# Router logits added up block by block during the output projection, in a hybrid attention and mixture-of-experts layer on one core

## Chip, cores, metric

The kernel runs on 1 core of a Trainium2 chip. The time is device microseconds of one launch; of several runs the median counts. Lower is better.

## What is computed

One transformer layer over 512 tokens of width 2048: a norm, one projection into three kinds of attention (differential, forgetting, and sparse), `w_out` with a residual, then a norm and a mixture of 64 experts in 8 groups, then a last norm. The part that matters here, cut from the reference:

```python
x = x + mix @ w_out[l]                 # 512 x 2048
h = rms_norm(x, ln2[l])
g_prob = softmax(h @ wg + bg)          # 8 groups
g_p, g_idx = top_k(g_prob, 1)
e_logits = h @ we + be                 # 64 experts
e_in = the 8 logits of the token's group
e_val, e_loc = top_k(e_in, 2)
weight = g_p * softmax(e_val)
# y = sum over the two experts: weight * (silu(h @ w_gate[e]) * (h @ w_up[e])) @ w_down[e]
x = rms_norm(x + y, ln_f)
```

All 64 experts are read from memory, gate, up and down each as one chunk of 2 MB; together 402 MB.

## The kernel before

**Stages.** Tiles of the input projection and the attention steps interleave up to about 820 us. Then the rest of the output projection: `w_out` in columns m = 0 to 3 of T = 512 each, rows in pieces c of 512. The pieces c = 1 lie inside the attention; the others, three per m, run as j = 0, 1, 2, each as 4 token tiles t of 12 products 128x128x512 (`out_products`, L1112; three because each value is split into a high and a low part). The sum of round m, tile t, stands in a PSUM bank `S[:, t // 2, t % 2]`; VectorE adds it to the residual `x_sb` (L2087, `wo_added`), ScalarE squares and sums it (L1695), SP stores the columns of m to `x2_dram` (`store_x2`, L757). Each weight piece is loaded by SP into a ring of three (L762), rounded by ScalarE (L1465) and split by GpSimd (L852).

**Router.** After the last product, TensorE turns the residual, 4 blocks of 4 transposes per token tile, columns taken with a stride of 16 (`turn_tile`, L1165); ScalarE copies each block to `hT` (L1685); `add_logits(t)` (L1203) makes 16 products with the router weights `rw_sb`, 72 columns wide, that VectorE has multiplied by ln2 (L2092). A product in full fp32 appears as two matmul records. With the logits and the reciprocal root (`rstd`) VectorE picks groups (L2106 onwards); `idx_ready` lets GpSimd gather the rows of group 0 from `x2_dram` (L865). TensorE picks rows for the experts (`pick_half`, L1285), and then does `gate_up` (L1363, L1364), `turn_hidden` (L1373), `down_product` (L1388) and `spread_result` (L1334) expert by expert.

**Loads.** SP's program is one queue in order. Expert chunks 0 and 1 are issued during the projection; then `store_x2(2)`, a wait for the last product, `store_x2(3)` and chunks 2 to 5 (`load_chunk`, L734). Chunk 8 waits for `x2_stored`, `x2_transposed` and `row2_sum`; then SP waits for the gathered rows (`xg_in[0]`) and loads chunk 6 in two halves (`second_gate`, L792); chunk 7 waits for `logits_ready`, since its place is under `hT`. Chunks 9 to 12 come in quarters (L747), each as the expert before has used a quarter; from 13 on each waits for its slot's user (`chunk_used`). There are 8 slots and the one place of chunk 6.

Of the kernel before, what the change touches and what calls it, by code (L numbers as in the profile page):

```python
# [37 lines left out]
N_GROUPS = 8  # L38
# [33 lines left out]
N_SMALLS = 12  # L72
# [19 lines left out]
RING = 3  # L92
# [259 lines left out]
def hybrid_block_moe_kernel(nc, x_in, ln1, w_in, diff_lambda, diff_subln, fox_bf, cmp_pos_k, cmp_w1_k,  # L352
# [3 lines left out]
    with ExitStack() as ctx:  # L356
# [6 lines left out]
        def sem(name):  # L363
            return ctx.enter_context(nc.semaphore(name))
# [15 lines left out]
        def region(at, *shape, memory=arena):  # L380
# [3 lines left out]
            if len(shape) == 1:  # L384
# [7 lines left out]
        hT = region(HT0, KT, T)  # L392
# [28 lines left out]
        chunk = [region(a, D_EXPERT * KT) for a in (AT0 + 12 * KB, AT0 + 28 * KB, AT0 + 44 * KB, X0, X0 + 16 * KB, RING0,  # L421
                                                            HT0 + 16 * KB, MIX0 + 16 * KB)]
# [63 lines left out]
        ln2_sb = tiny(KT)  # L486
        ss4 = tiny(NT)
# [115 lines left out]
        x2_stored, x2_transposed, x2_copied = sem("x2_stored"), sem("x2_transposed"), sem("x2_copied")  # L603
        logits_ready, g_max, g_exped, e_diff, e_exped = (sem("logits_ready"), sem("g_max"), sem("g_exped"),
# [52 lines left out]
        def _(sp):  # L657
# [12 lines left out]
                (ln2_sb, ln2[0].rearrange("(p k) -> p k", k=KT)),  # L670
            ]
# [87 lines left out]
            for n in range(ALL_TILES, ALL_WEIGHTS):  # L759
# [22 lines left out]
            for n in range(2, SLOTS):  # L782
                load_chunk(n)
            sp.wait_ge(x2_stored, 16 * NT)
            sp.wait_ge(x2_transposed, 4 * NT)
# [7 lines left out]
            sp.wait_ge(logits_ready, 1)  # L793
            load_chunk(SLOTS + len(ONCE))
# [50 lines left out]
        def _(pool):  # L845
# [51 lines left out]
            pool.wait_ge(x2_transposed, 4 * NT)  # L897
# [11 lines left out]
        def _(pe):  # L909
# [244 lines left out]
            turn_banks = (PT[:, 0, :], PT[:, 1, :], Oflat, S[:, 0, 0, :])  # L1154

            def turn_tile(t):

                for j in range(4):
                    g = 4 * t + j
                    if g >= 4:  # L1160
                        pe.wait_ge(x2_copied, g - 3)
                    if j == 0:
                        pe.wait_ge(wo_added, NT * (NT - 1) + t + 1)
                    for i in range(4):
                        ins = nc.tensor.transpose(turn_banks[j][:, i * P:(i + 1) * P], x_sb[:, t, 4 * j + i:D:KT], ident)  # L1165
                    ins.then_inc(x2_transposed, 1)
# [10 lines left out]
            for m in range(NT):  # L1177
                for j in range(3):
# [16 lines left out]
                    if j < 2:  # L1195
                        ins.then_inc(projected, 1)


            R = N_GROUPS + E_ALL
            def add_logits(t):  # L1200
                pe.wait_ge(x2_copied, 4 * t + 4)
                for k in range(KT):
                    ins = mm(PJ[:, t * R:(t + 1) * R], hT[:, k, t * P:(t + 1) * P], rw_sb[:, k, :],  # L1203
                             start=k == 0, stop=k == KT - 1)
                return ins

            pe.wait_ge(rw_ready, 1)
            turn_tile(0)
            for t in range(1, NT):
                turn_tile(t)  # L1210
                add_logits(t - 1)
            add_logits(NT - 1).then_inc(logits_ready, 1)
# [24 lines left out]
            def keep_busy(n):  # L1237

                for k in range(n):
                    mm(Oflat[:, 0:P], hT[:, k % (KT // 2), 0:P], ident, start=True, stop=True)  # L1240
# [209 lines left out]
        def _(act):  # L1450
# [229 lines left out]
            turn_banks = (PT[:, 0, :], PT[:, 1, :], Oflat, S[:, 0, 0, :])  # L1680

            def turn_copy(g):
                t, j = divmod(g, 4)
                act.wait_ge(x2_transposed, g + 1)
                fn(hT[:, 4 * j:4 * j + 4, t * P:(t + 1) * P], turn_banks[j].rearrange("p (a b) -> p a b", a=4), ACT.Copy)\  # L1685
                    .then_inc(x2_copied, 1)

            for m in range(NT):
                for t in range(NT):
# [7 lines left out]
                    if m == NT - 1 and t == NT - 2:  # L1697
                        for g in range(4):
                            turn_copy(g)
                for n in range(ALL_TILES + NT + 3 * m + 2, ALL_TILES + NT + 3 * m + 5):  # L1700
                    round_after(n)
            for g in range(4, 4 * NT):
                turn_copy(g)
                if g == 4 + NT:
                    for t in range(NT):
                        root(ss[:, t:t + 1], NT + 2 + t)
# [92 lines left out]
        def _(dve):  # L1799
# [565 lines left out]
```

## Time and profile before

| | us |
|---|---|
| median of 3 runs | 1950.96 (1949.98 to 1952.01) |
| profiled execution, span | 1948.3 |
| TensorE busy | 1871.1 (96%) |
| VectorE, ScalarE, GpSimd busy | 702.2, 585.3, 245.5 |
| DMA moved | 505.95 MB, mean 260 GB/s |

The profile gives for 40 slices of 48.7 us the busy share of each engine in tenths, the clock granted to TensorE, the share of the 16 DMA engines and what they moved. The chain of work that ended last is to 79% TensorE and 18% DMA. Other views are taken of stretches: sums per stretch, timelines of an engine, the instructions of a line.

### The profile page before, as it was taken

How to read it: one execution, taken by the hardware profiler on the slowest of the kernel's cores; microseconds unless marked ns; L12 is line 12 of the kernel's file. 1: busy time of each engine (PE TensorE's matmuls, PEld its weight loads, DVE VectorE, ACT ScalarE, POOL GpSimd, SP SyncE). 2: the span in 40 equal slices, each digit the busy share in tenths (PEclk: the TensorE clock that was granted, in tenths of full speed). 3: DMA queues.
4: the chain of work that ended last, by engine and by line, in shares of the span. 5: the costliest groups of instructions: out<-in, count | busy, mean ns of one | idle time of the engine just before them, and what ended most of it. 6: DMA issues, size and time to landing. Idle time of an engine off the chain costs nothing.

```text
span 1948.3 us, 28600 instructions
## 1 busy us (share of the span) xinstructions
PE 1871.1 (96%) x11936; PEld 1351.5 (69%) x11936; DVE 702.2 (36%) x1773; ACT 585.3 (30%) x1212; POOL 245.5 (13%) x208
## 2 busy tenths in 40 slices
PE   6999999999999999999999999989999899999996
PEld 5887777777777777788986656556565565655663
DVE  4331223333766668701142232322323123232322
ACT  5323333333543444422312231313213131121322
POOL 2433343333000000144100000000000000000000
PEclk9999999999999999999999999999999999999998
DMA  9553233233222231146499999999999999999994
GB/s 280 142 149 113 71 82 87 65 77 86 53 68 44 56 125 70 44 144 206 191 369 411 428 427 427 426 426 428 426 427 429 426 428 426 427 427 427 427 427 197
DMA packets 177393, 505.95 MB, mean 260 GB/s; under 512 B 52834, under 2 KB 136162, under 8 KB 151146
## 3 DMA queue, kind: packets, MB, share of 16 engines
q1 hardware_dynamic: 174954, 495.66, 66.4%
q0 software_dynamic: 2304, 8.39, 1.1%
q8 instruction: 97, 1.59, 0.3%
q14 instruction: 38, 0.31, 0.0%
HBM read 495.88 MB, written 16.53 MB: 263 GB/s over the span
## 4 chain that ended last, share of the span: by engine, by line
PE 79%; DMA 18%; ACT 1%; DVE 1%; issue 0%; SPq 0%; POOL 0%; POOLq 0%; ACTq 0%; DVEq 0%
PE banks L955 26%; PE banks L1363 12%; DMA at_region<-in_w_up 10%; PE banks L1112 9%; DMA x_region<-in_w_up 8%; PE banks L1388 7%; PE banks L1285 6%; PE banks L1364 3%; PE banks L1092 3%; PE banks L1064 2%; PE banks L1042 2%; PE banks L1334 2%; PE banks L1004 1%; PE banks L1203 1%; PE banks L1049 1%; PE banks L1373 1%
## 5 line engine op out<-in xcount | busy, mean ns | idle before, releaser
L955 PE MATMUL banks<-ht_rounded,ring_rounded 128*128 128x512 f32 x1056 | 359.3, 394 | 0.7 <-ACT at_region L1526 0.7
L955 PEld LDWEIGHTS banks<-ht_rounded,ring_rounded 128*128 128x128 f32 x1056 | 195.2, 188 | 53.5 <-issue 13.8
L1363 PE MATMUL banks<-at_region,ht_region 128*64 128x256 f32 x800 | 185.5, 392 | 13.3 <-DMA at_region<-in_w_up 13.3
L852 POOL TENSOR_TENSOR ring_rounded<-ring_region,at_rounded 128x512 fp32r<-128x512 f32 (+1 forms) x92 | 116.0, 1292 | 509.4 <-ACT at_rounded L1465 509.4
L1364 PE MATMUL banks<-at_region,ht_region 128*64 128x256 f32 x768 | 180.1, 395 | 0.0
L2257 DVE SCALAR_TENSOR_TENSOR at_rounded<-banks,small,ring_rounded 128x512 fp32r<-128x512 f32 x128 | 96.0, 750 | 208.4 <-ACT ring_rounded L1751 207.5
L1363 PEld LDWEIGHTS banks<-at_region,ht_region 128*64 128x64 f32 x800 | 112.1, 142 | 74.4 <-issue 27.7
L2250 DVE COPY consts<-banks 128x128 f32<-128x128 f32 x64 | 18.6, 291 | 397.9 <-PE banks L1373 397.9
L1751 ACT ACTIVATE ring_rounded<-banks,small 128x512 fp32r<-128x512 f32 x128 | 88.0, 688 | 240.1 <-PE banks L1388 240.1
L955 PE MATMUL banks<-ht_rounded,at_rounded 128*128 128x512 f32 x352 | 142.7, 405 | 1.0 <-ACT at_region L1518 0.7
L1741 ACT ACTIVATE ring_region<-banks,consts 64x256 f32<-64x256 f32 x64 | 30.1, 470 | 368.7 <-PE banks L1364 368.5
L955 PE MATMUL banks<-mix_rounded,at_rounded 128*128 128x512 f32 x352 | 137.6, 391 | 0.0
L955 PE MATMUL banks<-mix_rounded,ring_rounded 128*128 128x512 f32 x352 | 137.5, 391 | 0.0
L852 POOL TENSOR_TENSOR ring_rounded<-ring_region,ring_rounded 128x512 fp32r<-128x512 f32 x88 | 111.2, 1296 | 199.2 <-ACT ring_rounded L1465 199.2
L1112 PE MATMUL banks<-ring_rounded,ht_rounded 128*128 128x512 f32 x384 | 129.9, 392 | 0.0
L1285 PEld LDWEIGHTS banks<-ring_region,mix_region 128*128 128x128 f32 x512 | 116.7, 306 | 15.8 <-issue 12.2
L1285 PE MATMUL banks<-ring_region,mix_region 128*128 128x256 f32 x512 | 125.0, 399 | 0.0
L1363 PE MATMUL banks<-x_region,ht_region 128*64 128x256 f32 x480 | 107.9, 384 | 8.1 <-DMA x_region<-in_w_up 7.2
L1364 PE MATMUL banks<-x_region,ht_region 128*64 128x256 f32 x512 | 115.5, 384 | 0.0
L882 POOL DMA_INDIRECT out<-mix_region,g_idx x8 | 8.1, 1007 | 837.3 <-DVE mix_region L2267 837.3
L1364 PEld LDWEIGHTS banks<-at_region,ht_region 128*64 128x64 f32 x768 | 108.6, 143 | 0.0
L1363 PEld LDWEIGHTS banks<-x_region,ht_region 128*64 128x64 f32 x480 | 65.9, 138 | 45.6 <-issue 18.6
(300 smaller groups left out, 3473.7 us busy)
## 6 DMA issues: line engine op xcount, KB each, us to landing
at_region<-in_w_gate SPq DMA_DIRECT2D x24, 2048.0 KB, 29.8
at_region<-in_w_up SPq DMA_DIRECT2D x23, 2048.0 KB, 28.2
at_region<-in_w_down SPq DMA_DIRECT2D x22, 2048.0 KB, 24.4
ring_region<-in_w_in SPq DMA_DIRECT2D x36, 1024.0 KB, 6.0
x_region<-in_w_down SPq DMA_DIRECT2D x17, 2048.0 KB, 27.4
x_region<-in_w_up SPq DMA_DIRECT2D x15, 2048.0 KB, 30.0
x_region<-in_w_gate SPq DMA_DIRECT2D x14, 2048.0 KB, 30.2
ring_region<-in_w_gate SPq DMA_DIRECT2D x9, 2048.0 KB, 33.1
```

Source lines behind the costliest of these rows:

```text
L852: ins = nc.gpsimd.tensor_tensor(w_low[n % RING][:, ks, 0:width], ring[n % RING][:, ks, 0:width], w_high[n % 2][:, ks, 0:width].bitcast(F32 ...
L955: ins = mm(out, w[:, k, 0:width], h[:, k, :], start=k == 0 and i == 0, stop=k == KT - 1 and i == 2)
L1042: ins = mm(S[:, par, half, 0:W], q[pr][rows, cols], keys[kind == "win"][rows, 0:W], start=True, stop=True)
L1064: ins = nc.tensor.transpose(PT[:, half, kb * P:(kb + 1) * P], probs[:, n % 2, half, kb * P:(kb + 1) * P], ident)
L1092: ins = mm(o, v[:, kb, cols], pT[:, half, j * P:(j + 1) * P], start=kind == "fox" and kb == 0, stop=part != "slc" and kb == qb)
L1112: ins = mm(out, a[:, 4 * c + i, t * P:(t + 1) * P], b[:, i, :], start=first and i == 0 and k == 0, stop=last and i == 3 and k == 2)
L1285: mm(place[turn[j]][:, 0:HALF], rows[:, j, :], slots, start=True, stop=True).then_inc(picked, 1)
L1363: mm(place[0:CAP, 0:D_EXPERT], x, gate[j], start=j == 0, stop=j == KT - 1)
L1364: ins = mm(place[CAP:2 * CAP, 0:D_EXPERT], x, up[j], start=j == 0, stop=j == KT - 1)
L1388: ins = mm(PT[side * CAP:(side + 1) * CAP, m, :], hidT[:, j, :], down[:, j, (2 * side + m) * T:(2 * side + m + 1) * T], start=j == 0, stop ...
L1751: fn(y_high[:, m, :], PT[:, m, :], ACT.Copy, scale=own_weight[e8 % 2]).then_inc(y_a, 1)
L2257: v.scalar_tensor_tensor(y_low[:, m, :], PT[:, m, :], own_weight[e8 % 2], y_high[:, m, :].bitcast(F32), ALU.mult, ALU.subtract).then_inc(y ...
```

## The change

The logits are summed over m instead of over a whole turned residual. `turn_block(m, t)` turns 4 contiguous pieces of 128 columns of one block (m, t); `add_logits(m, t)` adds 4 products of it to the logits in `PJ`. In round m >= 1, the blocks of m - 1 are turned between the tiles of piece j = 0 and added between the tiles of j = 1. In the last round blocks (3,0) to (3,2) are turned and (3,0), (3,1) added between the tiles of j = 2 or right behind; block (3,3) follows with VectorE copying it. The turned blocks lie in four buffers of 2 KB per partition in place of `hT`. They share room with one chunk's slot (at 44 KB of the last region), which trades places with the slot in `hT`'s region: chunk 5 now goes to `hT`'s region and chunk 7, still waiting for `logits_ready`, to the buffers' place; it is issued ahead of chunk 8. The router weights are laid out in rows `(k p)`, one piece earlier; ln2 is loaded a second time in that order, as a thirteenth small table at the start of the kernel. ScalarE loads the table for its square root at the start of round 3.

```diff
-N_SMALLS = 12
+N_SMALLS = 13
+                (ln2_runs, ln2[0].rearrange("(k p) -> p k", p=P)),
...
-                if n == ALL_TILES + NT + RING + 1:
+                if n == ALL_TILES + NT + RING:
                     sp.wait_ge(out_done, OUTS[ALL_STEPS])
...
-                            sp.dma_start(dst, src[0].rearrange("(p k) n -> p k n", k=KT)).then_inc(rw_in, 16)
+                            sp.dma_start(dst, src[0].rearrange("(k p) n -> p k n", p=P)).then_inc(rw_in, 16)
+                if n == ALL_TILES + NT + RING + 1:
                     load_chunk(0)
...
             for n in range(2, SLOTS):
                 load_chunk(n)
+            sp.wait_ge(logits_ready, 1)
+            load_chunk(SLOTS + len(ONCE))
             sp.wait_ge(x2_stored, 16 * NT)
...
-            sp.wait_ge(logits_ready, 1)
-            load_chunk(SLOTS + len(ONCE))
...
+            turn_banks = (PT[:, 0, :], PT[:, 1, :], Oflat)
+            def turn_block(m, t):
+                block = NT * m + t
+                pe.wait_ge(wo_added, block + 1)
+                if block >= len(turn_banks):
+                    pe.wait_ge(x2_copied, block - len(turn_banks) + 1)
+                for i in range(4):
+                    ins = nc.tensor.transpose(turn_banks[block % len(turn_banks)][:, i * P:(i + 1) * P],
+                                              x_sb[:, t, m * T + i * P:m * T + (i + 1) * P], ident)
+                ins.then_inc(x2_transposed, 1)
+            def add_logits(m, t):
+                block = NT * m + t
+                if block == 0:
+                    pe.wait_ge(rw_ready, 1)
+                if block == NT * NT - 1:
+                    pe.wait_ge(x2_copied_v, 1)
+                else:
+                    pe.wait_ge(x2_copied, block + 1)
+                for i in range(4):
+                    ins = mm(PJ[:, t * R:(t + 1) * R], x2_turned[t][:, i, :], rw_sb[:, 4 * m + i, :],
+                             start=block == 0 and i == 0, stop=block == NT * NT - 1 and i == 3)
...
-                    if j < 2:
-                        ins.then_inc(projected, 1)
+                        if j < 2 and t == NT - 1:
+                            ins.then_inc(projected, 1)
+                        if j == 0 and m >= 1:
+                            turn_block(m - 1, t)
+                        if j == 1 and m >= 1:
+                            add_logits(m - 1, t)
+                        if j == 2 and m == NT - 1 and t >= 1:
+                            turn_block(m, t - 1)
+                            if t >= 2:
+                                add_logits(m, t - 2)
+            turn_block(NT - 1, NT - 1)
+            add_logits(NT - 1, NT - 2)
+            add_logits(NT - 1, NT - 1)
...
 # ScalarE, per round
+                    if n == ALL_TILES + NT + 3 * m + 2:
+                        for t in range(NT):
+                            turn_copy(m, t)
...
 # VectorE
             for m in range(NT):
-                if m == NT - 2:
-                    dve.wait_ge(rw_in, 32)
-                    v.tensor_tensor(rw_sb, rw_sb, bcast(ln2_sb, 2, N_GROUPS + E_ALL), ALU.mult).then_inc(rw_ready, 1)
                 for t in range(NT):
                     add_out(m, t)
+                if m == 0:
+                    dve.wait_ge(rw_in, 32)
+                    v.tensor_tensor(rw_sb, rw_sb, bcast(ln2_runs, 2, N_GROUPS + E_ALL), ALU.mult).then_inc(rw_ready, 1)
+            dve.wait_ge(x2_transposed, NT * NT)
+            dve.wait_ge(logits_added, NT * (NT - 1))
+            v.tensor_copy(x2_turned[NT - 1], (PT[:, 0, :], PT[:, 1, :], Oflat)[(NT * NT - 1) % 3].rearrange("p (a b) -> p a b", a=4)).then_inc(x2_copied_v, 1)
```

## Rows read from the trace of the kernel before

**Rows 1.** The page: GB/s moved in 40 equal slices of 48.7 us each.

```profile
GB/s 280 142 149 113 71 82 87 65 77 86 53 68 44 56 125 70 44 144 206 191 369 411 428 427 427 426 426 428 426 427 429 426 428 426 427 427 427 427 427 197
```

**Rows 2.** Stretches: length, PE, PEld, DVE, ACT, POOL busy, clock, DMA share, GB/s.

```profile
822.00:950.00 128.00, 128.00 (x566) 106.01 (x565) 17.88 (x23) 30.94 (x43) 53.64 (x42) 1.00 0.42 136
...
980.00:988.00 8.00, 7.86 (x64) 7.63 (x64) 4.37 (x14) 1.63 (x4) 0.20 (x1) 1.00 0.62 204
...
994.00:1002.00 8.00, 8.00 (x94) 8.00 (x92) 3.63 (x14) 1.85 (x3) 0.00 (x0) 1.00 0.87 322
...
1050.00:1055.00 5.00, 5.00 (x36) 2.54 (x34) 0.97 (x4) 0.47 (x1) 0.00 (x0) 1.00 0.78 288
...
1100.00:1900.00 800.00, 763.94 (x5388) 491.39 (x5388) 223.42 (x496) 189.16 (x351) 14.47 (x19) 0.99 1.01 427
```

**Rows 3.** Timeline of SP's queue, 950 to 1055 us: start, duration, line, target<-source.

```profile
951.69 0.37 SPq L757 DMA_DIRECT2D x_scratch<-mix_region  x1
...
984.15 0.33 SPq L792 DMA_DIRECT2D mix_region<-in_w_up  x1
...
1051.75 0.33 SPq L734 DMA_DIRECT2D at_region<-in_w_down  x1
```

**Rows 4.** Timeline of TensorE at the end of the projection.

```profile
950.49 0.40 PE L1112 MATMUL banks<-at_rounded,x_rounded 128*128 128x512 f32 x1
950.73 3.78 PE L1165 MATMUL banks<-consts,mix_region 128*128 128x128 f32 x32
```

**Rows 5.** Timelines of VectorE and ScalarE, 950 to 973 us; idle time before in brackets.

```profile
950.93 0.69 DVE L2087 TENSOR_TENSOR mix_region<-mix_region,banks 128x512 f32<-128x512 f32 x1 [2.05 <-PE banks L1112]
951.53 0.15 DVE L2097 TENSOR_REDUCE small<-small 128x1 f32<-128x4 f32 x1
...
972.44 0.19 DVE L2106 TENSOR_TENSOR at_region<-banks,small 128x32 f32<-128x32 f32 x1 [11.29 <-PE banks L1203]
...
951.37 2.06 ACT L1685 ACTIVATE ht_region<-banks 128x512 f32<-128x512 f32 x4 [1.74 <-PE banks L1165]
```

**Rows 6.** Chain that ended last, 950.5 to 973 us: start, us, what.

```profile
950.89 3.62 PE banks L1165 x32
954.50 3.53 PE banks L1203 x32
```

**Rows 7.** Timeline of TensorE where small instructions meet wide ones.

```profile
504.33 0.60 PE L1064 MATMUL banks<-consts,at_region 128*128 128x128 f32 x4
504.76 0.39 PE L1085 MATMUL banks<-at_region 128*128 128x128 f32 x2
...
753.95 0.50 PE L1112 MATMUL banks<-at_rounded,ht_rounded 128*128 128x512 f32 x1
754.29 0.40 PE L1112 MATMUL banks<-ring_rounded,ht_rounded 128*128 128x512 f32 x1
```

**Rows 8.** Kernel start: timelines of five engines; last, the packets of 32 to 34 us.

```profile
28.47 4.32 SPq L699 DMA_DIRECT2D small<-in_cmp_pos_v  x1
...
36.86 0.71 DVE L1832 TENSOR_TENSOR lam_tmp<-lam_sb 128x128 f32<-128x128 f32 x1 [4.12 <-DMA small<-in_ln]
...
39.21 0.82 PE L977 MATMUL banks<-consts,tab_sb 33*20 33x384 f32 x2
...
53.88 1.92 ACT L1465 ACTIVATE ring_rounded<-ring_region 128x2048 fp32r<-128x2048 f32 x1 [1.51 <-DMA ring_region<-in_w_in]
...
55.87 5.03 POOL L852 TENSOR_TENSOR ring_rounded<-ring_region,ring_rounded 128x512 fp32r<-128x512 f32 x4 [9.04 <-ACT ring_rounded L1465]
...
DMA packets 2383, 0.04 MB, mean 18 GB/s; under 512 B 2382, under 2 KB 2382, under 8 KB 2382
```

**Rows 9.** The first gather (timeline); the seven others (line L874) and their landing.

```profile
978.76 1.17 POOL L865 DMA_INDIRECT mix_region<-x_scratch,idx_i  x1 [42.53 <-issue]
...
L874 POOL DMA_INDIRECT mix_region<-x_scratch,g_idx x7: 1018/1046/1051, 1021.2 to 1750.6; - x7
...
DMA to landing us min/median/max: 10.3/11.6/13.4
```

More of the change, by code:

```diff
@@ L419, in hybrid_block_moe_kernel @@
         w1 = [region(AT0 + (16 + 16 * j) * KB, KT, CMP_HIDDEN) for j in range(2)]
-        chunk = [region(a, D_EXPERT * KT) for a in (AT0 + 12 * KB, AT0 + 28 * KB, AT0 + 44 * KB, X0, X0 + 16 * KB, RING0,
-                                                            HT0 + 16 * KB, MIX0 + 16 * KB)]
+        chunk = [region(a, D_EXPERT * KT) for a in (AT0 + 12 * KB, AT0 + 28 * KB, X0, X0 + 16 * KB, RING0,
+                                                            HT0 + 16 * KB, AT0 + 44 * KB, MIX0 + 16 * KB)]
+        x2_turned = [region(a, 4, P) for a in (AT0 + 44 * KB, AT0 + 46 * KB, AT0 + 56 * KB, AT0 + 58 * KB)]
         xT = region(HT0, 2, KT, HALF)
@@ L486, in hybrid_block_moe_kernel @@
         ln2_sb = tiny(KT)
+        ln2_runs = tiny(KT)
         ss4 = tiny(NT)
@@ L1152, in _ @@
             diff_banks = (PT[:, 0, :], PT[:, 1, :], PJ[:], Oflat)
[L1154 to L1166, printed above, removed]
+            R = N_GROUPS + E_ALL
+            turn_banks = (PT[:, 0, :], PT[:, 1, :], Oflat)
[19 more added lines that the diff above has]
+                             start=block == 0 and i == 0, stop=block == NT * NT - 1 and i == 3)
+                ins.then_inc(logits_ready if block == NT * NT - 1 else logits_added, 1)
             pe.wait_ge(diff_ready, 1)
@@ L1194, in _ @@
                             ins.then_inc(wo_ready, 1)
-                    if j < 2:
-                        ins.then_inc(projected, 1)
[L1199 to L1212, printed above, removed]
+                        if j < 2 and t == NT - 1:
[11 more added lines that the diff above has]
+            add_logits(NT - 1, NT - 1)
             def place_rows(c):
@@ L1239, in keep_busy @@
                 for k in range(n):
-                    mm(Oflat[:, 0:P], hT[:, k % (KT // 2), 0:P], ident, start=True, stop=True)
+                    mm(Oflat[:, 0:P], ident, ident, start=True, stop=True)
             keep_busy(8)
@@ L1678, in _, with turn_copy @@
                 round_after(n)
[L1680 to L1685, printed above, removed]
+            turn_banks = (PT[:, 0, :], PT[:, 1, :], Oflat)
+            def turn_copy(m, t):
+                block = NT * m + t
+                act.wait_ge(x2_transposed, block + 1)
+                if m >= 1:
+                    act.wait_ge(logits_added, block - NT + 1)
+                fn(x2_turned[t], turn_banks[block % len(turn_banks)].rearrange("p (a b) -> p a b", a=4), ACT.Copy)\
                     .then_inc(x2_copied, 1)
             for m in range(NT):
+                if m == NT - 1:
+                    fn(warm, ident[:, 0:1], ACT.Sqrt)
                 for t in range(NT):
@@ L1696, in _ @@
                         .then_inc(row2_sum, 1)
-                    if m == NT - 1 and t == NT - 2:
-                        for g in range(4):
-                            turn_copy(g)
+                    if m == NT - 1 and t < NT - 1:
+                        turn_copy(m, t)
+                if m == NT - 1:
+                    break
                 for n in range(ALL_TILES + NT + 3 * m + 2, ALL_TILES + NT + 3 * m + 5):
                     round_after(n)
[L1702 to L1706, printed above, removed]
+                    if n == ALL_TILES + NT + 3 * m + 2:
+                        for t in range(NT):
+                            turn_copy(m, t)
+            for t in range(NT):
+                root(ss[:, t:t + 1], NT + 2 + t)
             act.wait_ge(g_max, 1)
```

6 lines of the change are left out of this document (3 added, 3 removed).

## The prediction

> **What bounds the kernel now.** I read the slices first. TensorE is busy nearly throughout, so its line doesn't say what bounds. The line of the bytes does: little until slice 20, then 426 to 429 GB/s slice after slice [rows 1]. From 1100 to 1900 us the mean is 427 GB/s at a busy share of 1.01 [rows 2]: the expert weights come as fast as they can, and no TensorE work in there counts. So the end is set by when this stream starts, by the bytes (the same in both kernels), and by what it loses before 1100.
>
> The stream can't start before the last w_out product: store_x2(3) and the chunks behind it in SP's program wait for it. SP issues the store at 951.69 [rows 3], 1.2 us after the last wide product of L1112 starts at 950.49 [rows 4], and the chunks right behind it.
>
> Before that, TensorE is the bound: from 822 to 950 us it is busy for 128.00 of 128.00 us while the DMAs are at 0.42 [rows 2]. A wide product takes 0.23 us to the next start, at its end too (950.49 to 950.73 [rows 4]); a record's own 0.40 overlaps with the next, so I price by starts. There is no gap for other work.
>
> **The losses of the stream that can be won back.** Against 427 GB/s [rows 2]: 980 to 988 at 204 GB/s loses 8 x (1 - 204/427) = 4.2 us; 994 to 1002 at 322 loses 2.0; 1050 to 1055 at 288 loses 1.6. Sum 7.8. In the first, SP had nothing to issue: it waited for the gathered rows until 984.15 [rows 3]. In the second it waited for gate_up of expert 0, quarter by quarter; in the third for expert 5 (down load issued at 1051.75 [rows 3]). Counted by busy share instead (0.62, 0.87, 0.78) it is 3.0 + 1.0 + 1.1 = 5.2 us: slow packets may not come back. The start-up loss (951 to 958) comes in both kernels.
>
> **What the change moves ahead of that point.** 64 transposes and 64 logit matmuls (128 records, two each, L1203) run after the last wide product, in one row until 972.3: this is 21.5 us of TensorE, from 950.9 to 972.44, where VectorE's first routing step starts [rows 4, 5]. The change puts them between the wide products. Before the last wide product now lie 12 blocks of m = 0 to 2 and blocks (3,0) and (3,1) as transposes: 14 x 4 = 56; and 12 + 1 = 13 blocks of logits: 52 matmuls, 104 records. Blocks (3,2) and (3,3) stay behind it.
> - Transposes: 32 in 3.62 us, 0.113 each [rows 6]; 56 are 6.3 us.
> - Logits: 32 records in 3.53 us, 0.110 each [rows 6]; 104 are 11.5 us.
> - Going back to wide products: the first wide one after small ones starts at 753.95 and its successor at 754.29, 0.34 where 0.23 is usual; and the transposes at 504.33 to 504.76 cost their 0.108 each all the same [rows 7]. So 0.11 us per return. Returns: 12 for transposes (first piece), 12 for logits (second piece), 2 in the last piece: 26 x 0.11 = 2.8 us. Bounds 0 and 2.8; I take it whole, since the row is of this very pattern.
>
> Delay of the last wide product: 6.3 + 11.5 + 2.8 = 20.6 us. Nothing hides it.
>
> At this place a rule of the Trainium skill speaks against my last term: "TensorE: Matmul & The Clock Gate", section "Step-by-step: what each phase is for", says that the next tile's weights load while the present matmul runs. By it each block's first load vanishes under the wide product ahead, for 3 us less and no return cost. The rows at 504.33 and 753.95 show no gain on entry and 0.11 lost on return, so this case's trace doesn't agree, and the sum stays; the case is a rival below.
>
> **Waits that the change adds.** ScalarE copies four blocks (0.60 each, 2.1 for four [rows 5]) behind the first rounding of each round. The next rounding there waits for TensorE's first piece anyway and comes some 1.1 us later (last transposes and last copy); GpSimd's split behind it takes 5.0 [rows 8], 1.9 + 5.0 + 1.1 = 8.0, against 10.9 us (48 x 0.23 less a little) of the second piece. TensorE's waits for x2_copied and wo_added lie one tile product (2.7 us) or more behind their cause, the adds being 0.69 us [rows 5]. Cost nothing; without the 2.9 us of cover it would be 1 us per round. The router weights' two loads are issued one piece sooner, right behind a ring load and a whole piece (some 11 us) before the next; VectorE's multiply by ln2 moves from round 2 to the end of round 0, where its next add is a whole round away. Nothing.
>
> **The start of the kernel.** ln2_runs is a thirteenth small load, 2048 elements of 4 bytes, like cmp_pos_k and cmp_pos_v. SP's issue of pos_v stands for 4.32 us behind pos_k; from 32 to 34 us 2382 short packets pass, which is 1.7 us for 2048 [rows 8]. So one more costs 1.7 to 4.3 us. Two consumers: smalls_in now ends at 36.8 (VectorE waits 4.12 for it), TensorE wants it at 39.21, so 2.4 us are free; and the ring load of tile 3, behind the w1 loads, whose rounding starts at 53.88 on its landing; its split ends at 60.9 [rows 8] and TensorE wants it after two tiles and a turn from 40.0, near 62.5: 1.6 us free. With 1.7 us hardly anything happens, with 4.3 it costs 2.7. I take 0.5, by the packets, since the loads here are bound by them. TensorE carries it to 950.
>
> **Sum on the DMA path.** +20.6 + 0.5 - 7.5 = +13.6 us. I take 7.5 of 7.8 back, since with six gathers in it the stretch from 1100 to 1900 still has 427 GB/s.
>
> **Is it really won back?** For that TensorE must not be later than the stream. After the last wide product at T (before: 950.7): transposes (3,2) 0.46, logits (3,1) 0.88, transposes (3,3) 0.46, logits (3,2) 0.88 with VectorE's copy of (3,3) beside them, logits (3,3) 0.88, and 0.3 for hand-overs: logits at T + 3.9. But VectorE makes the copy ahead of the four sums of squares (two steps of 0.15 [rows 5] and their links each), ending near T + 2.7; then come the sums, 1.0, ScalarE's roots and the reciprocal, 0.7: rstd at about T + 4.4. Before it was T + 21.7. So routing starts 20.6 + 0.5 + 4.4 - 21.7 = +3.8 us later. The gather (issued at 978.76, on hand at 984.15, 5.4 us, with the queue almost dry [rows 3, 9]) now meets some four queued chunks; the seven others, under full load, took 10.3 to 13.4, median 11.6 [rows 9]: +6.2. TensorE's expert work starts +10 us, and expert 5's release, which issued the stalled load, with it. The stream at that place is at +13.6 + (nothing left to win): 3.6 us later than TensorE. So the queue holds work all the time, and all three losses go. The queue's depth agrees: from T + 1, 1 MB of x2, six chunks of 2.1 MB and the gather are 14.7 MB, 34 us; quarters are wanted from about 32 us on, with 2 MB of second_gate between.
>
> The profiled execution has a span of 1948.3 us; the median of the runs is 1950.96, 2.7 more. 1948.3 + 13.6 = 1961.9 as span, **1964.5 us** as median.
>
> **Rivals.**
> - Forecast, as worked out: 1964.5, with bounds: without the return cost and the start +17.8 - 7.8 = +10 (1961); with 2.7 at the start, 5.2 won back and 21 of delay +18.3 (1969.3). Chance 0.74.
> - TensorE becomes late instead of the stream: the gather stays behind the queued chunks for their whole 24 us, not 12. Then TensorE is at +3.8 + 24 - 5.4 = +22.4, the queue runs dry as at 1051, and the end goes with TensorE: about 1973. Against it: the seven gathers under full load. Chance 0.09.
> - Small instructions cost between wide ones only their columns: 0.227 x 128/512 = 0.057 per transpose and 0.032 per logit record, 3.2 + 3.3 = 6.5 us of delay, and with 0.5 and 7.5 the time is 1950.5, no change. Or, milder, only the first of each of 27 blocks costs nothing, and the return neither: 17.8 - 3.0 + 0.5 - 7.5 = +7.8, 1958.8. The page of the Trainium skill named above would give this milder form. For both: TensorE's load line is busy 106 of 128 us, not all [rows 2]. Against: [rows 7]. Chance 0.07 for the mild, 0.05 for the full form.
> - Faster: the 160 small instructions vanish under the wide products, in the 17% where no weights load. Price: delay 0, routing 17 us earlier, 7.5 us of idle queue gone: 1943. It decides for faster only once the delay is under about 4 us, 0.025 per instruction, a quarter of any row. Chance 0.03.
> - The change doesn't take effect as said: the last block's chain behind T could stay as long as now if the copies ran late. Then the delay adds to both paths: 1968 to 1972, chance 0.02.
>
> **Numbers.** Range 1958 to 1970: the forecast with its bounds, and the mild form of the third. A measurement of this kernel can tell about 0.2%, 3.9 us, from no change. Slower by more: 0.92; within: 0.05; faster: 0.03.
>
> **What would show each step.** The last L1112 product near 971 to 972; 0.34 at each return; SP's x2 store and chunks 20 to 21 us later; routing's first VectorE step near 976; the gather landing in 10 to 13 us; 427 GB/s from then on with no dip at 980, 994 or 1050; the last load 13 us later. Wrong if the last wide product moves by less than 15 us, if a dip stays, or if the projections at 62 us wait for their split by over 1 us.

## The result, and the profile after

The changed kernel takes 1962.94 us (median of four, 1960.01 to 1963.49) against 1950.53 beside it (1949.98 to 1952.01): ratio 1.0058, interval 1.0046 to 1.0070, 12.4 us slower. The profiled execution has a span (first to last instruction) of 1961.0 us, 12.7 more than before's 1948.3.

The page first: bytes moved in 40 slices of 49.0 us. Slice 20, which begins at 980 us, now has 419 where [rows 1] has 369, and the one ahead of it 102 where there was 191.

```profile
GB/s 270 146 150 113 73 79 86 65 84 78 65 55 44 76 129 45 44 142 170 102 419 427 427 426 427 427 428 426 427 427 428 425 428 426 428 427 426 426 427 199
```

Stretches of the changed kernel, columns as in [rows 2]:

```profile
822.00:950.00 128.00, 128.00 (x624) 106.88 (x622) 17.03 (x21) 38.02 (x53) 53.68 (x43) 1.00 0.41 136
...
979.00:992.00 13.00, 9.58 (x81) 9.38 (x80) 6.27 (x26) 0.43 (x2) 1.43 (x2) 0.87 1.01 429
992.00:1002.00 10.00, 9.24 (x35) 8.33 (x36) 3.46 (x8) 3.79 (x8) 0.00 (x0) 0.83 1.00 426
1002.00:1014.00 12.00, 12.00 (x137) 12.00 (x138) 6.10 (x19) 1.97 (x3) 0.00 (x0) 1.00 1.00 414
1014.00:1050.00 36.00, 35.57 (x253) 22.85 (x250) 8.30 (x21) 6.92 (x12) 1.20 (x2) 1.00 1.02 418
...
1060.00:1068.00 8.00, 8.00 (x56) 3.98 (x54) 2.50 (x7) 1.84 (x3) 0.00 (x0) 1.00 1.01 428
1100.00:1900.00 800.00, 763.40 (x5328) 492.81 (x5326) 225.18 (x498) 191.12 (x355) 14.41 (x19) 0.98 1.01 427
```

The three dips of [rows 2] (204, 322 and 288 GB/s) are gone. The projection is still TensorE's for 128.00 of 128.00 us, with 58 more records in it. One thing is new: the granted clock, 1.00 in the stretches of [rows 2] up to 1055, is 0.87 and 0.83 on average in the two stretches from 979 to 1002.

SP's queue: store, first chunk, load behind the gather, first quarter, and the down load that expert 5 releases.

```profile
971.86 0.37 SPq L760 DMA_DIRECT2D x_scratch<-mix_region  x1
972.27 0.51 SPq L737 DMA_DIRECT2D x_region<-in_w_gate  x1
...
992.64 0.33 SPq L798 DMA_DIRECT2D mix_region<-in_w_up  x1
...
1004.74 0.33 SPq L750 DMA_DIRECT2D at_region<-in_w_up  x1
...
1061.55 0.33 SPq L737 DMA_DIRECT2D x_region<-in_w_down  x1
```

Against [rows 3] the store is 20.2 us later, the load behind the gather 8.5, expert 5's release 9.8. The end follows neither of the last two: +20.2 for the start of the stream, less 7.5 won back in it, is the +12.7. Not all of the 20.2 is the change's doing. The last wait of TensorE ahead of the rest of the projection is some 130 us earlier (first line before, second after):

```profile
817.29 1.09 PE L1092 MATMUL banks<-at_region 128*64 128x128 f32 x16 [0.83 <-ACT at_region L1600]
818.50 1.09 PE L1096 MATMUL banks<-at_region 128*64 128x128 f32 x16 [0.83 <-ACT at_region L1613]
```

The changed kernel is 1.2 us late already there. From this mark to the start of the last wide product it is 133.20 us before and 152.17 after: the blocks delay it by 19.0 us.

The chain of waits of the changed kernel, 940 to 1003 us (start, us, what), shows what the blocks cost and what stands behind the last wide product:

```profile
943.20 0.44 PE banks L1168 x4
943.63 2.77 PE banks L1116 x12
946.40 0.84 PE banks L1181 x8
947.25 2.81 PE banks L1116 x12
...
958.23 5.54 PE banks L1116 x24
...
967.40 0.85 PE banks L1181 x8
968.25 2.82 PE banks L1116 x12
971.07 0.44 PE banks L1168 x4
...
972.82 0.69 DVE at_region L2115
...
981.33 11.30 DMA mix_region<-x_scratch,idx_i
992.76 9.12 PE banks L1298 x32
```

24 wide products with one return in them take 5.54; less some 0.09 for the return that is 0.227 each, 2.72 for twelve. So a block of transposes costs 0.44 + 2.77 - 2.72 = 0.49 and a block of logits 0.84 + 2.81 - 2.72 = 0.93: 14 x 0.49 + 13 x 0.93 = 19.0 us, the same as between the marks.

### The profile page after: what moved, and what is told of

Read it like the earlier page. It is cut to its first block, busy times and chain, and to the rows that moved or that the text cites. A ratio compares the mean times of both kernels' runs of the same rounds, so it can differ in the third digit from the quotient of the medians.

```text
span 1961.0 us, 28624 instructions
## 1 busy us (share of the span) xinstructions
PE 1879.4 (96%) x11936; PEld 1354.3 (69%) x11936; DVE 704.1 (36%) x1774; ACT 585.3 (30%) x1212; POOL 245.4 (13%) x208
## 4 chain that ended last, share of the span: by engine, by line
PE 77%; DMA 19%; ACT 1%; DVE 1%; issue 1%; SPq 0%; POOL 0%; POOLq 0%; ACTq 0%; DVEq 0%
PE banks L959 25%; PE banks L1376 11%; DMA at_region<-in_w_up 10%; PE banks L1116 9%; DMA ring_region<-in_w_up 9%; PE banks L1401 7%; PE banks L1298 6%; PE banks L1377 3%; PE banks L1096 3%; PE banks L1068 2%; PE banks L1046 2%; PE banks L1347 2%; PE banks L1008 1%; PE banks L1053 1%; PE banks L1181 1%; DMA mix_region<-x_scratch,idx_i 1%
## 5 line engine op out<-in xcount | busy, mean ns | idle before, releaser
L1377 PE MATMUL banks<-at_region,ht_region 128*64 128x256 f32 x800 | 187.3, 395 | 0.0
L1376 PE MATMUL banks<-at_region,ht_region 128*64 128x256 f32 x736 | 166.2, 385 | 11.3 <-DMA at_region<-in_w_up 11.3
L1376 PEld LDWEIGHTS banks<-at_region,ht_region 128*64 128x64 f32 x736 | 101.2, 139 | 50.7 <-issue 22.7
L1376 PE MATMUL banks<-x_region,ht_region 128*64 128x256 f32 x512 | 118.6, 392 | 12.4 <-DMA ring_region<-in_w_up 12.4
L1377 PE MATMUL banks<-x_region,ht_region 128*64 128x256 f32 x512 | 113.5, 380 | 0.0
L1377 PEld LDWEIGHTS banks<-at_region,ht_region 128*64 128x64 f32 x800 | 112.8, 143 | 0.0
L1376 PEld LDWEIGHTS banks<-x_region,ht_region 128*64 128x64 f32 x512 | 71.1, 141 | 49.8 <-issue 21.0
```

Source lines behind the costliest of these rows:

```text
L1376: mm(place[0:CAP, 0:D_EXPERT], x, gate[j], start=j == 0, stop=j == KT - 1)
L1377: ins = mm(place[CAP:2 * CAP, 0:D_EXPERT], x, up[j], start=j == 0, stop=j == KT - 1)
```

## The experiments

I take three marks from every trace: W, the start of the last wide w_out product; R, SP's issue of the load that expert 5's gate_up releases; E, the span. The question is whether W or R sets E. A ratio is against the kernel before as it ran beside that kernel; beside `wide`, `wide8` and `before8` its median was 1949.76.

```
kernel        W        gather: issue, us to SP's next load   R         E        median   ratio [interval]
before        950.49   978.76   5.4                          1051.75   1948.3   1950.5
after         970.67   981.33  11.3                          1061.55   1961.0   1962.94  1.0058 [1.0046, 1.0070]
more_before   977.09   987.75  10.9                          1068.30   1967.5   1968.61  1.0094 [1.0076, 1.0111]
late2         972.98   985.50  11.5                          1066.79   1963.2   1963.36  1.0065 [1.0048, 1.0082]
late10        969.73   989.40  11.0                          1070.01   1965.2   1968.91  1.0099 [1.0082, 1.0116]
kept_busy     971.85   982.51  11.3                          1061.13   1962.3   1962.46  1.0060 [1.0044, 1.0077]
behind        951.29   980.34   9.6                          1057.25   1953.7   1956.36  1.0032 [1.0019, 1.0045]
behind7       951.63   980.69   4.6                          1053.66   1950.3   1951.63  1.0005 [0.9996, 1.0015]
half          962.54   981.25  11.9                          1062.96   1959.7   1959.06  1.0044 [1.0030, 1.0059]
small13       953.10   981.40   5.4                          1054.37   1949.1   1950.85  (one run)
wide          951.30   980.66   4.3                          1054.96   1948.7   1950.63  1.0008 [0.9999, 1.0017]
wide8         951.05   980.41   4.2                          1053.41   1949.3   1952.47  1.0012 [1.0003, 1.0021]
before8       952.57   980.87   4.2                          1053.83   1952.0   1952.5   1.0010 [1.0000, 1.0019]
```

**Does the end follow the last wide product?** more_before is the changed kernel with thirty more 128-column products ahead of it, read by nobody:

```diff
                         if j == 1 and m >= 1:
                             add_logits(m - 1, t)
+                            if t == NT - 1:
+                                for k in range(10):
+                                    mm(Oflat[:, 0:P], ident, ident, start=True, stop=True)
```

> The changed kernel with 10 idle-target products (20 matmul records) more at the end of the second piece of rounds 1 to 3, which nothing reads: TensorE gets 3 x 2.4 = 7.3 us more ahead of the last wide product. Theory 'stream' (the end is the start of the weight stream plus its bytes, no idle queue left to win): the last wide product and SP's next store 7.3 us later, and the whole 7.3 us in the time, about 1970.2. Rival 'swallowed' (the stream still has idle queue after 980 that takes up a delay, as it did with 7.8 of 20 us in the step from the kernel before): at most half of it shows, 1966 or less.

W is 6.4 us later than in after, E 6.5 and the median 5.7. From the mark near 818 us to W it is 158.77 us, 6.6 more than in after: the thirty cost 0.22 each, not the 0.24 that I had put in, but what they cost came through whole. There is no slack ahead of W, and nothing under the wide products for it to vanish in.

**And does it not follow what comes behind?** The same products behind W and ahead of the last block of logits, 10 and 42 of them:

```diff
             turn_block(NT - 1, NT - 1)
             add_logits(NT - 1, NT - 2)
+            for k in range(10):            # late10: 42
+                mm(Oflat[:, 0:P], ident, ident, start=True, stop=True)
             add_logits(NT - 1, NT - 1)
```

> The changed kernel with 10 products nobody reads (2.4 us of TensorE) between the logits of blocks (3,2) and (3,3), behind the last wide product: routing, gather and expert work come 2.4 us later, the stream starts as before. Theory 'stream': TensorE is 2.9 us ahead of the stream (expert 5's release +9.8 us against +12.7 for the end), so this costs 0 to 0.3 us. Rival 'TensorE's chain' (gather and first experts set the end): +2.4 us, 1965.3.

> As late2, with 42 products (10.1 us). Theory 'stream': the slack of 2.9 us is used up, the queue runs dry where expert 5's release issues a load (near 1070 us) and perhaps where expert 0's quarters are wanted; the time grows by 10.1 - 2.9 = 7.2 us, to about 1970. Rival 'TensorE's chain': +10.1, 1973. Rival 'stream has more room' (quarters and slots never bind): under 4 us.

late2 delays the gather by 4.2 and R by 5.2 us in its profile, in which W too is 2.3 later, though nothing was put ahead of it; the median rises by 0.4. late10 delays R by 8.5 and costs 6.0, a little less than expected. A dip is back just there (stretch of late10):

```profile
1068.00:1074.00 6.00, 6.00 (x44) 2.94 (x40) 0.97 (x4) 1.16 (x2) 0.00 (x0) 1.00 0.82 298
```

So two paths lead to E, and the later one sets it. Where no dip shows, E - W is 990.3 (after), 990.4 (more_before), 990.2 (late2) and 990.45 (kept_busy). Where one does, E - R is 896.5 (before), 896.5 (behind), 896.6 (behind7), 896.7 (half); late2, where both are due at once, has 896.4, and late10 and small13 are somewhat under it with 895.2 and 894.7. In after the stream is due at 970.7 + 990.3 = 1961.0, TensorE's path at 1061.55 + 896.5 = 1958.1: 2.9 us of slack behind W, none ahead of it. The 2.9 is good to some 2 us only: small13 does what before does, with R 101.3 us behind W in both, and its E - R is 1.8 lower, so that four kernels agree to 0.3 is in part luck.

**Is the lower clock part of the price?** TensorE waits 4.18 us for the gather, and the 32 picks behind it take 9.12 us. kept_busy fills this wait:

```diff
             place_slots(0)
-            keep_busy(6)
+            keep_busy(22)
```

> The changed kernel with 22 instead of 6 products nobody reads behind place_slots, so TensorE works on while it waits for the first gather. In the changed kernel it idles 4.2 us there, its granted clock is 0.83 from 992 to 1002 us, and 32 picks take 9.1 us where they took 7.4 to 7.8. Expected: clock 1.00 there, picks 7.5 to 7.8 us, expert 0 some 1.3 us earlier. Theory 'stream': the time stays (within 0.5 us of the changed kernel). Rival 'TensorE's chain': 1.3 us faster, 1961.6.

TensorE in kept_busy at the same place:

```profile
990.83 2.51 PE L1253 MATMUL banks<-consts 128*128 128x128 f32 x21
993.96 7.51 PE L1298 MATMUL banks<-ring_region,mix_region 128*128 128x256 f32 x32 [0.62 <-DMA mix_region<-x_scratch,idx_i]
```

The clock from 990 to 1000 is 1.00 (0.83 in after), the picks take 7.51, and R comes 0.4 us earlier though W came 1.2 later. The time is the same within what can be told, -0.5 us. The slower clock is real, but lies in the slack.

**Is it the place of the work or what comes with it?** behind has the changed kernel's buffers, copies and small tables, with all sixteen blocks after the last wide product:

```diff
-                        if j == 0 and m >= 1:
-                            turn_block(m - 1, t)
-                        if j == 1 and m >= 1:
-                            add_logits(m - 1, t)
-                        if j == 2 and m == NT - 1 and t >= 1:
-                            turn_block(m, t - 1)
-                            if t >= 2:
-                                add_logits(m, t - 2)
...
+            for b in range(NT * NT):
+                turn_block(*divmod(b, NT))
+                if b >= 2:
+                    add_logits(*divmod(b - 2, NT))
```

The copies move behind ScalarE's roots, and VectorE's sums go ahead of its copy. behind7 also moves chunk 7's load (load_chunk(SLOTS + len(ONCE))) behind the gather.

> The changed kernel's buffers, slots and loads, but all 16 blocks turned and added behind the last wide product (and the sums of squares ahead of VectorE's copy). Nothing delays the stream: last wide product near 950.5 to 951.5. Routing starts 21.5 to 23 us behind it, as in the kernel before. Chunk 7 is now asked for at logits_ready, ahead of the first gather, so the queue is one chunk (4.9 us) fuller when the gather comes. Theory 'two paths' (the end is the later of the stream and of TensorE's chain through the gather; in the kernel before, TensorE's chain set it at expert 5): the gather takes 9 to 11 us instead of 5.4, the chain and the end come 4 to 6 us later than in the kernel before: 1954.5 to 1956.5. Rival 'idle queue' (only the idle time of the queue counts, and here 4.2 us of it at 980 are gone): 1944 to 1947.

> As behind, but chunk 7 is loaded behind the halves of chunk 6, so after the gather, as in the kernel before. Theory 'two paths': the gather lands in 5 to 6 us again and the time is that of the kernel before, 1950 to 1952. It then shows that the small buffers, the thirteenth small table, the slots and the order of the router weights cost nothing. Rival 'buffers or small table cost': over 1953.

behind7 is 1.1 us slower than before (interval 0.9996 to 1.0015, that is -0.8 to +2.9 us): buffers, hand-overs, the order of the blocks and the thirteenth table together cost about that, 3 us at most. behind is 5.8 us slower, less than half of after's 12.4, with W at 951.29. In it chunk 7 goes ahead of the gather; the gather then takes 9.6 us, and TensorE stands waiting for it (first fence), while the queue runs dry a little later (second):

```profile
990.07 7.49 PE L1293 MATMUL banks<-ring_region,mix_region 128*128 128x256 f32 x32 [2.48 <-DMA mix_region<-x_scratch,idx_i]
```

```profile
990.00:1000.00 10.00, 9.93 (x64) 9.73 (x66) 5.71 (x11) 3.80 (x8) 0.00 (x0) 1.00 0.59 211
1000.00:1010.00 10.00, 10.00 (x112) 10.00 (x110) 3.85 (x16) 1.97 (x3) 0.00 (x0) 1.00 0.80 287
```

This tells what binds in the kernel before: not the stream's start, which in behind is 0.8 us from where it was, but TensorE's path behind W. The gather is issued 1.6 us later and takes 4.2 more, R comes 5.5 later, and the median rises by 5.8. In before itself the gather is not on this path. It has landed at 984.15, and TensorE goes on with products that nobody reads (`keep_busy`) until 984.55; only then come the picks (line below, under "What does an empty queue cost?").

**Half of it.** half has the blocks of m = 0 and 1 inside the projection and those of m = 2 and 3 behind it:

```diff
-                        if j == 0 and m >= 1:
+                        if j == 0 and 1 <= m < NT - 1:
                             turn_block(m - 1, t)
-                        if j == 1 and m >= 1:
+                        if j == 1 and 1 <= m < NT - 1:
                             add_logits(m - 1, t)
```

> Blocks of columns 0 and 1 are turned and added between the wide products, as in the changed kernel, those of columns 2 and 3 behind the last one. Delay of the last wide product 8 x (0.49 + 0.94) = 11.4 us (14 and 13 blocks gave 19.0 to 20.2). Stream path: 11.4 - 7.8 = +3.6. TensorE's chain: routing where it was or 1 us later, but the gather now comes with four chunks queued and takes 10 to 11.5 us: +6 to +7.5. Theory 'two paths': the later one counts, 1956.5 to 1958.5. Rival 'by dose' (time in proportion to the delay, 12.4 x 11.4/20): 1957.6 with the chain ahead of the stream and no dip near expert 5; told apart by the trace: in 'two paths' the queue still runs dry where expert 5's release issues its load. Rival 'stream alone': 1954.

W is 12.0 us later than before, of which the blocks make 11.4 (144.61 us from the mark to W, against 133.20). The median is 8.5 us later, above what I expected. By the stream E would be 962.54 + 990.3 = 1952.8; it is 1959.7, which is R + 896.7. Its chain of waits, then two stretches:

```profile
981.25 11.83 DMA mix_region<-x_scratch,idx_i
993.22 10.08 PE banks L1297 x32
```

```profile
990.00:1000.00 10.00, 6.78 (x19) 5.63 (x20) 1.74 (x4) 1.89 (x4) 0.00 (x0) 0.66 0.99 421
1000.00:1010.00 10.00, 10.00 (x86) 9.77 (x87) 6.96 (x20) 1.89 (x4) 0.00 (x0) 1.00 0.63 227
```

The queue is full enough to stretch the gather to 11.8 us, TensorE idles 6.0 for it, and the picks run at a mean clock of 0.66 and take 10.08 instead of 7.5. Those 2.6 us, on the binding path here, are what the expectation lacked. The dip near expert 5 is there (287 GB/s from 1062 to 1068 us), which "by dose" had excluded.

**The thirteenth table alone**, on the kernel before:

```diff
-N_SMALLS = 12
+N_SMALLS = 13
...
+                (ln2_runs, ln2[0].rearrange("(k p) -> p k", p=P)),
```

> The kernel before with the thirteenth small table (ln2 in runs of 128, 2048 elements of 4 bytes) and nothing else. By the changed kernel's trace the first split and all behind it were 1.3 us late already ahead of that load. Expected: the w1 loads are issued 1.5 to 2 us later, the split of tile 3 still comes in time, nothing in TensorE's program waits longer, and the time is that of the kernel before within its own spread. Rival: 1 to 4 us of wait at the first products behind the small tables, carried to the end.

1950.85 us in one run lies within the runs of before, but one run can't tell 0.5 us. All the profiles together say a little more. GpSimd's second split of w_in starts at 33.6 to 34.6 us in the four kernels with twelve tables (mean 34.1) and at 33.5 to 35.4 in the nine with thirteen (34.5); its third at 54.9 to 55.9 (55.3) and at 55.2 to 57.8 (56.6). W is at 951.4 on average in the four with all router work behind it and twelve tables, and at 952.0 in the three with thirteen. That would fit a cost of 0 to about 1 us, but the scatter from profile to profile is larger: W lies between 950.49 and 952.57 with the same twelve tables. The w1 loads came no later (issued at 34.51 against 34.57 in before), where the expectation had 1.5 to 2 us. Whether the 1.2 us by which after is late at the first mark are the table or scatter stays open.

**Is there another way to shorten the chain behind the projection?** If before is bound by TensorE's chain, then a shorter one should win. wide leaves the wide products alone and turns the logits around: router weights stationary, 512 tokens moving, so 64 products become 16, and four small transposes turn the result back.

```diff
+                for k in range(4 * j, 4 * j + 4):
+                    ins = mm(PJ[0:R, :], rw_sb[:, k, :], hT[:, k, :], start=k == 0, stop=k == KT - 1)
...
+            for t in range(NT):
+                ins = nc.tensor.transpose(PT[:, 0, t * R:(t + 1) * R], sq[0][0:R, t * P:(t + 1) * P], ident[0:R, 0:R])
```

> The kernel before, all router work behind the last wide product, but each logit product has the router weights as weights (72 columns) and 512 tokens moving: 16 products of two records at 0.224 us (7.2 us) instead of 64 at 0.22 (14.1 us), then a copy of 0.69 us and four transposes. Routing starts about 16.4 instead of 21.7 us behind the last wide product. Theory 'two paths' (before, TensorE's chain set the end, with 7.5 us of room in the stream): the chain wins 5.3 us and gives part of it back, since the gather comes while chunks 5 and 8 are still queued (8 to 11 us instead of 5.4): 1946 to 1950. Rival 'stream' (a shorter chain does nothing, only the stream's start counts): 1950.5, no change.

It was the same as before, 1950.63. TensorE in wide:

```profile
955.46 3.60 PE L1222 MATMUL banks<-ht_region,at_region 128*72 128x512 f32 x8
```

Four products (eight records) take 3.43 us to the next start at 958.89, 0.43 per record. I had expected 0.224, from products of 256 columns on half the array whose two sides alternate. At 0.43 four such products last as long as the sixteen narrow ones (3.53 in [rows 6]), and the chain is no shorter. It is even 2.4 us longer: the picks start 36.46 us behind W, in before 34.06. Of this 1.3 us come from a lower clock, with which TensorE works on 32 records of `keep_busy` for 5.45 us instead of 3.82 (granted 0.72 from 979 to 985):

```profile
978.85 5.45 PE L1262 MATMUL banks<-consts,ht_region 128*128 128x128 f32 x32
```

The edit failed to do what it was for. That a shorter chain makes the kernel before faster stays untested.

**What does an empty queue cost?** wide8 and before8 are wide and before with chunk 8 (load_chunk(SLOTS + len(ONCE) + 1)) issued behind the gather:

```diff
             sp.wait_ge(row2_sum, NT * NT)
-            load_chunk(SLOTS + len(ONCE) + 1)
             sp.wait_ge(xg_in[0], 16)
...
                 sp.dma_start(second_gate[k], sources[kind][:, e, half]).then_inc(once_in, 16)
+            load_chunk(SLOTS + len(ONCE) + 1)
```

> As wide, with chunk 8 asked for behind the gather (after chunks 6 and 7), so the gather meets a queue that is nearly dry: 5.5 to 6.5 us. Theory 'two paths': the whole 5 us show, less the third's release: 1945 to 1947.5. Rival 'stream': 1950.5; rival 'no contention at the gather': the same time as wide.

> The kernel before with chunk 8 behind the gather and nothing else. Its gather already met a queue within 1.3 us of dry, so it can win at most that: the gather in 4.5 to 5.4 us, the time within 1 us of the kernel before. The stream loses 4.9 us more at 970 to 984, which 'two paths' says is free (7.5 us of room), and 'idle queue' prices at +4.9: 1955.5.

Stretches of before8, then the start of the picks in before and in before8:

```profile
976.00:982.00 6.00, 5.39 (x57) 5.01 (x56) 5.35 (x24) 0.23 (x1) 1.14 (x1) 1.00 0.33 135
982.00:988.00 6.00, 5.88 (x56) 5.65 (x56) 3.14 (x13) 0.68 (x2) 0.28 (x2) 1.00 0.56 153
994.00:1002.00 8.00, 8.00 (x83) 7.90 (x84) 5.31 (x16) 0.24 (x1) 0.00 (x0) 1.00 0.98 413
1050.00:1055.00 5.00, 5.00 (x46) 3.16 (x42) 0.76 (x4) 0.47 (x1) 0.00 (x0) 1.00 1.01 426
```

```profile
984.55 7.54 PE L1285 MATMUL banks<-ring_region,mix_region 128*128 128x256 f32 x32
986.63 7.54 PE L1285 MATMUL banks<-ring_region,mix_region 128*128 128x256 f32 x32
```

The gather lands in 4.2 us instead of 5.4, but this can't show: the picks start 34.06 us behind W in before and in before8, without a wait, because `keep_busy` holds TensorE until then. The 2.1 MB that the stream puts off would be 4.9 us if the stream bound throughout. The median is 2.7 us above that of before, the ratio 1.0010 (interval 1.0000 to 1.0019, so 0 to 3.7 us); wide8 lies above wide by 0.8 us going by the ratios and by 1.8 going by the medians. So the idle queue costs some 2 us, not 4.9 and perhaps not nothing. The trace shows where the rest goes: the two later dips of before, 2.0 and 1.6 us, are gone (413 and 426 GB/s), since the load put off is fetched there. 4.9 - 3.6 = 1.3; E - W is 1.6 more than in before, which is inside the scatter. So "7.5 us of room" in my expectation was wrong at this place. 4.2 of them are the idle queue at 980 itself, and only what is idle behind it can take up a loss there.

The second offset is the weaker one: in wide, wide8 and before8 E - R is 893.7, 895.9 and 898.2. Over all kernels in which TensorE's path is the later one it holds to some 2 or 3 us, also where no load was moved (wide, small13).

None of these kernels beat the one before.

## Why the prediction was right, and where it missed

**The direction held, and so did the two main terms.** Work put ahead of the last wide product delays the stream by its own length. more_before shows the end moving with W, late2 shows it not moving with what lies behind, and behind7 shows that the rest of the change is worth about 1 us, 3 at most. One statement on the kernel before was wrong all the same, see the last paragraph.

**The delay of the last wide product was 19.0 us, not 20.6.** This is the term that was mis-sized, and returns account for most of it: I priced 26 at 0.11 = 2.8 us from a single pair of starts [rows 7]; they cost 0.05 behind transposes and 0.09 behind logits, some 1.8 in all. Logit records came at 0.105 rather than 0.110 (10.9 us, not 11.5), transposes at 0.110 (6.2, not 6.3). That is 18.9 by parts and 19.0 by blocks and by the marks. The pair of [rows 7] was read rightly but is not the whole return, as a block of after shows:

```profile
856.51 0.40 PE L1116 MATMUL banks<-at_rounded,x_rounded 128*128 128x512 f32 x1
856.75 0.60 PE L1168 MATMUL banks<-consts,mix_region 128*128 128x128 f32 x4
857.11 0.47 PE L1116 MATMUL banks<-at_rounded,ht_rounded 128*128 128x512 f32 x1
857.42 0.39 PE L1116 MATMUL banks<-ring_rounded,ht_rounded 128*128 128x512 f32 x1
...
859.96 0.60 PE L1168 MATMUL banks<-consts,mix_region 128*128 128x128 f32 x4
```

The wide product behind the block takes 0.31 to its successor, but it starts only 0.36 behind the first transpose, 0.08 sooner than four records of 0.110 would let it. The twelve up to the next block take 2.85 us, 0.13 more than 2.72, so 0.05 is what is left of the loss.

**The start's +0.5** can be neither confirmed nor refused: the means above give +0.6 for W, within the scatter, and the profile of after has 1.2 in this place. In the sum the two misses work against each other: 1.6 too much for the delay, 0.7 too little here, so that +13.6 came near to +12.7 partly by luck. (The upper bound has a slip of its own: 21 + 2.7 - 5.2 is 18.5, not 18.3.)

**The 7.5 us won back held.** E - W fell from 1948.3 - 950.49 = 997.8 to 990.3. All three dips went. With small13's 996.0 in place of 997.8 it would be 5.7, so the profiles alone give it to some 2 us. The two stretches at 414 and 418 GB/s from 1002 to 1050 still give up 12 x 13/427 + 36 x 9/427 = 1.1 us.

**Behind the last product:** the routing starts 2.6 us later than before, not 3.8. VectorE's timeline after the last product:

```profile
972.82 0.69 DVE L2115 COPY at_region<-banks 128x512 f32<-128x512 f32 x1 [1.03 <-PE banks L1168]
973.43 0.14 DVE L2118 TENSOR_REDUCE small<-small 128x1 f32<-128x4 f32 x1
...
975.00 0.19 DVE L2127 TENSOR_TENSOR at_region<-banks,small 128x32 f32<-128x32 f32 x1
```

From W to the first routing step it is 4.3 us, near the 4.4 worked out, which I had counted from T = W + 0.2. The delay of W, 20.2 instead of 21.1, makes the other 0.9 us of the difference. The gather took 11.3 us, +5.9 where I had +6.2. What I did not foresee is the clock: the wait grew to 4.18 us, the clock fell, and the picks took 1.6 us more. 2.6 + 5.9 + 1.6 is 10.1, less 0.3, since before's picks start only 0.4 us behind the gather's landing and after's 0.1; the first quarter load and expert 5's release came 9.8 later, where I had forecast 10. So 10 was right as a sum, with the routing put too late and the clock left out. The slack of TensorE against the stream, forecast as 3.6, is 2.9 by the offsets, give or take 2.

**The rivals.** "TensorE becomes late" did not come about in after, but was only some 3 us away, and it is what binds in half and late10. The gather did not stay behind the queued chunks for 24 us in any run. "Faster" and the full form of "small instructions cost only their columns" fall with 0.49 and 0.93 per block. For the mild form the blocks' own records are the measure: 4 x 0.110 = 0.44 and 8 x 0.105 = 0.84. With the first record hidden and no return they would have cost 0.33 and 0.74; they cost 0.49 and 0.93, more than their records, not less. The mild form had been drawn from the rule of the Trainium skill ("TensorE: Matmul & The Clock Gate", section "Step-by-step: what each phase is for") that the next tile's weights load while the present matmul runs. This case's trace gives a whole block no gain by it. Whether the rule itself fails here it does not show: a block ends 0.08 us sooner than its records add up to, and the wide products behind it lose more than that. What the mild form lacked is this loss.

**The first step named the wrong start.** The prediction said that before's end is set by when the stream starts, by its bytes and by its losses. The sum came out near because it counted the losses, but these are made by TensorE's path: before's end is R + 896.5 = 1948.3, while W + 990.3 would be 1940.8. With the same start the stream could have ended 7.5 us sooner had TensorE asked for its loads in time. The change lays 20.2 on the stream's start, and E takes up the rest, +12.7; the path that bound gets 9.8 and becomes the second.

## What to carry to other kernels

When a saturated stream can only start behind a phase that one engine fills completely, work moved into that phase costs its full length; what it frees behind the phase is worth at most what the stream was idle there. Measure the offset to the end of each of the two paths (from the last product, from the first load that compute releases): the smaller slack tells what a further edit is worth. Count idle time of the stream only if it lies behind the place where you add a loss. And keep the queue in mind that a short transfer on the chain must share: one chunk more ahead of it took the gather here from 5.4 us to 9.6. Whether that costs anything depends on what else the engine has to do until it lands.

## What the runs showed of the hardware

- A 1 MB gather beside the weight stream took 4.2 us from issue to SP's next load with an empty queue (before8), 4.3 to 5.4 with an almost empty one (wide, behind7, before), 9.6 with one chunk more (behind), 10.9 to 11.9 with a full one.
- TensorE's granted clock fell around the wait for this gather: idle 0.62 us (kept_busy) or 2.48 (behind) and the stretch from 990 to 1000 stays at 1.00, with 32 picks in 7.5 us; idle 4.18 (after), 0.83 and 9.12 us; idle 5.0 to 5.7 (more_before, late10, late2), 9.8 to 10.0 us; idle 6.03 (half), 0.66 and 10.08 us. At 2.4 GHz for 1.00 these means are mixtures of it and the lower level, 1.2 GHz. Some 10 us earlier it fell in some profiles and not in others with the same work: 32 small records from 979 on took 3.82 us in wide8 and 5.45 in wide. Why is open.
- A float32 product with 512 moving columns on the whole array took 0.43 us per record, two records each: four of them gain nothing on sixteen products of 72 columns.
- Four float32 transposes of 128 columns between wide products of 0.227 us cost 0.49 us, eight records of 72 columns 0.93.
- From one profile to another the last wait ahead of the projection's rest lies between 817.29 and 820.81 us, while from there to W it is 133.19 to 133.21 us in the seven kernels that have all router work behind W and 152.15 to 152.17 in after, late2, late10 and kept_busy. A difference of 1 or 2 us between two profiles is put down to an edit only behind such a mark.
